# Attention output and last third of the down projection tile by tile, with first products of the next stage behind the last tile

**Profile.** How to read it: one execution, slowest core, us unless ns; L and a number is a source line. 1 busy time by engine, 2 the same in 40 slices (tenths; PEclk the granted TensorE clock), 3 DMA queues, 4 the chain that set the end, 5 groups by cost and what they waited for, 6 DMA issues and landing times. The chain is left out here.

```text
span 2432.8 us, 28069 instructions
## 1 busy us (share of the span) xinstructions
PE 2062.2 (85%) x11661; PEld 1424.8 (59%) x11661; DVE 1088.8 (45%) x2069; ACT 614.1 (25%) x1150; POOL 83.5 (3%) x103
## 2 busy tenths in 40 slices
PE   4977889999989798799999989777787999577773
PEld 2455458887864465388877767666445767432331
DVE  2058364445442685634436375565245444411113
ACT  1035222223221263322223232342134221000001
POOL 0000000000000000000000000211000000000001
PEclk8899989999999899899999989999898999698886
DMA  6120122332230300223322241000110234699994
GB/s 222 35 70 1 35 70 73 109 104 70 87 104 26 112 1 1 70 70 113 104 70 95 78 173 55 2 3 22 35 52 1 87 121 156 242 346 398 400 396 178
DMA packets 146768, 266.75 MB, mean 110 GB/s; under 512 B 6696, under 2 KB 69391, under 8 KB 146447
## 3 DMA queue, kind: packets, MB, share of 16 engines
q1 hardware_dynamic: 140302, 241.85, 28.5%
q0 software_dynamic: 3456, 12.58, 1.4%
q10 hardware_dynamic: 2880, 10.49, 1.1%
HBM read 250.22 MB, written 18.87 MB: 111 GB/s over the span
## 5 line engine op out<-in xcount | busy, mean ns | idle before, releaser
L235 PE MATMUL ps<-arena 64*64 64x64 f32 (+10 forms) x6136 | 871.4, 362 | 156.1 <-DMA arena<-in_moe_w_gu 53.5
L235 PEld LDWEIGHTS ps<-arena 64*64 64x64 f32 (+2 forms) x6136 | 458.6, 153 | 542.0 <-issue 397.2
L245 PE MATMUL ps<-arena 128*128 128x128 f32 (+2 forms) x1181 | 185.6, 308 | 144.6 <-DVE arena L881 38.2
L245 PEld LDWEIGHTS ps<-arena 128*128 128x128 f32 (+2 forms) x1181 | 148.3, 157 | 199.6 <-issue 84.0
L370 DVE TENSOR_SCALAR arena<-arena 128x1024 int32<-128x1024 int32 (+1 forms) x212 | 143.5, 677 | 153.1 <-PE ps L241 92.3
L239 PE MATMUL ps<-HTr,WH0r 128*128 128x512 f32 x416 | 165.1, 397 | 3.9 <-ACT T16r L377 3.9
L239 PE MATMUL ps<-HTr,WH1r 128*128 128x512 f32 x416 | 165.0, 397 | 3.9 <-ACT T16r L377 3.9
L377 ACT ACTIVATE WH1r<-arena 128x1024 fp32r<-128x1024 f32 x86 | 91.5, 1064 | 226.9 <-DVE slot1r L373 93.7
L377 ACT ACTIVATE WH0r<-arena 128x1024 fp32r<-128x1024 f32 x84 | 89.3, 1063 | 214.1 <-DVE slot0r L373 76.2
L241 PE MATMUL ps<-T16r,WH1r 128*128 128x512 f32 x352 | 139.2, 396 | 0.0
L241 PE MATMUL ps<-T16r,WH0r 128*128 128x512 f32 x352 | 139.2, 395 | 0.0
(11 more groups left out here) (346 smaller groups left out, 2800.9 us busy)
## 6 DMA issues: line engine op xcount, KB each, us to landing
arena<-in_moe_w_gu SPq DMA_DIRECT2D x32, 2048.0 KB, 16.8
arena<-in_w_gate_up SPq DMA_DIRECT2D x44, 1024.0 KB, 7.6
arena<-in_moe_w_down SPq DMA_DIRECT2D x32, 1024.0 KB, 14.9
arena<-in_w_down SPq DMA_DIRECT2D x8, 2048.0 KB, 7.9
arena<-in_w_in SPq DMA_DIRECT2D x7, 2048.0 KB, 15.9
arena<-in_w_in SPq DMA_DIRECT2D x9, 1024.0 KB, 5.4
arena<-in_w_o SPq DMA_DIRECT2D x4, 2048.0 KB, 8.4
y_scr<-arena ACTq DMA_DIRECT2D x16, 512.0 KB, 7.0
```

The lines of the kernel that those rows point to most:

```text
L235: return e.matmul(o, l, r, start=start, stop=stop, skip_group_check=True)
L245: return e.transpose(o, i, ident[0:n, 0:n])
```

**Starting point.**

- median of 3 runs: 2440.76 us (2436.75 to 2444.39)
- the profiled execution: 2434.64 us, its span 2432.8 us
- granted TensorE clock, mean over the span: 0.931
- DVE, ACT, POOL busy: 1088.8, 614.1, 83.5 us
- DMA: 266.75 MB, mean 110 GB/s

**Task.**

```python
for i in range(DEPTH):
    h = rms_norm(x, g_mix_pre[i])
    proj = h @ w_in[i]                      # queries, keys, values, memory queries: 1408 columns
    tok = mixer_a(...) if i == 0 else mixer_b(...)   # banded, or full with normed and rotated heads
    mkv = mem_n @ w_mem_kv[i]               # keys and values of 256 memory tokens
    mo = memory_attention(qm, km, vm)
    o = jnp.concatenate([tok, mo], axis=-1) @ w_o[i]
    x = x + rms_norm(o, g_mix_post[i])
    h = rms_norm(x, g_ffn_pre[i])
    gu = h @ w_gate_up[i]
    f = (jax.nn.silu(gu[..., :D_FF]) * gu[..., D_FF:]) @ w_down[i]    # D_FF = 2816
    x = x + rms_norm(f, g_ffn_post[i])
```

**Modification.**

- **Attention output:** tile outside, column half inside. The split of the first gate weights moves ahead of the stage's own steps on DVE and ACT.
- **First gate chunk:** its four banks are computed in two halves of 256 tokens. Three banks' first halves follow the turn of tile 2, then come the turn of tile 3, the fourth bank's first half, and the four second halves once tile 3 is split. Mask and subtraction of a tile now follow the scaling of the next tile instead of preceding it.
- **Start of down:** the first two parts of the activation are split in gate chunk 3, their high half into ROW; the post-norm row's load moves to down's fourth part. Down begins with these two parts for all four tiles.
- **Last third of down:** tile by tile, in the order (i, h) = (0,0) (1,0) (0,1) (1,1) (2,0) (2,1), turn 0, (3,0), turn 1, (3,1). For l = 0 one bank of the next memory product follows, with turn 2 in it, and then turn 3 and the projection. For l = 1 turn 2, the first 256 tokens of columns 12 and 13, turn 3; the second 256 tokens open `p_columns`. The split for the z columns is done tile by tile in the chain; its low halves lie over operands of down and wait for the last bank. The first z weights' high half gets a place of its own (ZW, over the memory input).
- **Projection of l = 1:** waits for each tile separately; the key turns of memory half 0 and the `p_prepare` of earlier tiles come between tiles; the second memory bank follows the last tile; its key turns go into attention before units 3 and 6. The keys get a buffer of their own (KMH). The third projection weight goes into T16 instead of a ring slot, after the last square of down.
- **Memory keys of l = 0:** splits wait for their own bank alone; ACT moves all four turns.

```diff
         def load(e, j):
+            if j == T16J:
+                e.wait_ge(*a_post["dn", 0, "x", 3])
+                e.dma_start(jobs[j][0][0](T16f), jobs[j][0][1]).then_inc(*d_t16.up(j))
+                return
...
+        def p_qkv_second(e):
+            for i in range(NT):
+                e.wait_ge(*v_post["dn", 0, "out", i, 1])
+                for c in range(3):
+                    if i == 0:
+                        loaded(e, QKVJ(1, c))
+                    p_qkv_bank(e, 1, i, c)
+                if i < 2:
+                    p_mkv_turn(e, 1, 0, i)
+                if i:
+                    p_prepare(e, 1, 0, i - 1)
...
+            p_mkv_bank(e, 1, 1)
+            slot_done[T16J] = slot_done[MKV(1)]
+            p_prepare(e, 1, 0, 3)
...
+        MEM_AT = {3: (1, 0), 6: (1, 1)}
+        def made_ready(e, l, n, prepare, memory):
+            for g, i in prepared_before(n):
+                prepare(e, l, g, i)
+            if l == 1 and n in MEM_AT:
+                memory(e, 1, *MEM_AT[n])
...
         def v_post_step(e, tag, i):
+            late = tag == ("dn", 1)
...
-            if i:
+            if late and i == 3:
+                v_post_low(e, tag, 0)
+            elif i:
                 v_post_out(e, tag, i - 1, 0)
...
+            if late and i == 3:
+                v_post_low(e, tag, 1)
+                v_post_out(e, tag, i - 1, 0)
...
-            if i and z["split"]:
-                e.wait_ge(*vec.last)
-                v_split(e, (T16f, T16r), (HTf, HTr), tile_of(i - 1), *tag, i - 1)
-            if i < NT:
                 e.wait_ge(*g_pow[(*tag, "x", i)])
...
                 e.tensor_scalar(z["scr"](i), X[:, i], RS2[:, c], None, ALU.mult).then_inc(*v_post.up(*tag, "normed", i))
+            if i and z["split"]:
+                e.wait_ge(*vec.last)
+                v_post_high(e, tag, i - 1)
+                if not late or i >= 3:
+                    e.wait_ge(*vec.last)
+                    v_post_low(e, tag, i - 1)
...
         def p_wo(e, l):
-            for h in range(2):
-                loaded(e, WOJ(l, h))
-                w = slot_w(512)(slot(WOJ(l, h)))
-                for i in range(NT):
+            for i in range(NT):
+                for h in range(2):
...
+                if i:
+                    p_post_turn(e, tag, i - 1)
...
         def p_gate_up(e, l):
+            halved(e, tag, 1)
+            first = [(q, j) for q in range(2) for j in range(2)]
+            for q, j in first:
+                if (q, j) == first[-1]:
+                    p_post_turn(e, tag, 3)
+                p_gate_bank(e, l, 0, q, j, slice(0, 256))
+            halved(e, tag, 3)
+            for q, j in first:
+                p_gate_bank(e, l, 0, q, j, slice(256, 512))
...
         def v_gate_up(e, l):
+                if c == 3:
+                    e.wait_ge(*vec.last)
+                    v_split(e, (ROW, ROWr), FTc[0], chunk(0), "f", l, 0)
...
         def p_down(e, l):
+            for i, h in ((0, 0), (1, 0), (0, 1), (1, 1), (2, 0), (2, 1), (3, 0), (3, 1)):
+                if (i, h) == (3, 0):
+                    p_post_turn(e, tag, 0)
+                if (i, h) == (3, 1):
+                    p_post_turn(e, tag, 1)
+                part(4 + h, i, range(16, 22)).then_inc(*p_post.up(*tag, "bank", h, i))
+            if l == 0:
+                p_mkv_bank(e, 1, 0, lambda k: p_post_turn(e, tag, 2) if k == 2 else None)
+                p_post_turn(e, tag, 3)
+            else:
+                p_post_turn(e, tag, 2, sideb)
+                e.wait_ge(*a_half["w", ZJ[0], 1024])
+                halved(e, tag, 1)
+                for c in (12, 13):
+                    p_column_bank(e, c, slice(0, 256))
+                p_post_turn(e, tag, 3, sideb)
...
         def p_columns(e):
+            halved(e, ("dn", 1), 3)
+            for c in (12, 13):
+                p_column_bank(e, c, slice(256, 512))
...
-                    e.wait_ge(*v_post["dn", 1, "end"])
+                    e.wait_ge(*v_post["dn", 1, "sum", 3])
                     e.dma_start(x_scr.rearrange("(i p) d -> p i d", p=P), X).then_inc(*d_xio.up("out"))
```

More of the change, by code:

```diff
@@ L404, in p_mkv_layer, with p_mkv_bank @@
-        def p_mkv_layer(e, l):
+        KM = place("KM", U0 + 15872, 512).rearrange("p (i m) -> p i m", i=2)
+        HALVES = [(i, hp) for i in range(2) for hp in range(2)]
+        def p_mkv_bank(e, l, i, between=lambda k: None):
             loaded(e, MKV(l))
             w = slot_w(512)(slot(MKV(l)))
[L407 to L413, removed]
-            slot_done[MKV(l)] = (p_mkv, ("mkv", l, 1))
[L415 to L434, removed]
@@ new lines, in p_mkv_bank, with a_mkv_bank @@
+            bk = bank(e, ("mkv", l, i), a_mkv, ("vm", l, i))
+            for k in range(8):
+                between(k)
+                t = mm(e, bk, MEMT[:, k, i * P:(i + 1) * P], w[:, k, :], k == 0, k == 7)
+            t.then_inc(*p_mkv.up("mkv", l, i))
+            slot_done[MKV(l)] = (p_mkv, ("mkv", l, 1))
+        def a_mkv_bank(e, l, i):
+            e.wait_ge(*p_mkv["mkv", l, i])
+            bk = held("mkv", l, i)
+            e.activation(KM[:, i, :], bk[:, 0:256], ACT.Copy).then_inc(*a_mkv.up("km", l, i))
+            e.activation(VM[:, i, :], bk[:, 256:512], ACT.Copy).then_inc(*a_mkv.up("vm", l, i))
@@ new lines, in p_mkv_turn, with a_mkv_turn @@
+        def p_mkv_turn(e, l, i, hp):
+            bk = bank(e, ("kms", l, i, hp), a_mkv, ("kms", l, i, hp))
+            e.wait_ge(*v_mkv["split", l, i, hp])
+            for x in range(4):
+                t = tr(e, bk[:, x * P:(x + 1) * P], KMH[:, x * P:(x + 1) * P])
+            t.then_inc(*p_mkv.up("kms", l, i, hp))
+        def a_mkv_turn(e, l, i, hp):
+            e.wait_ge(*p_mkv["kms", l, i, hp])
+            e.activation(KMS[:, :, 2 * hp:2 * hp + 2, i * P:(i + 1) * P], held("kms", l, i, hp).rearrange(
+                "p (v h q) -> p v h q", v=2, h=2), ACT.Copy).then_inc(*a_mkv.up("kms", l, i, hp))
@@ L2476, in vector @@
                 v_norm_tile(e, "mem", i)
+            for i, hp in HALVES:
+                v_mkv_split(e, 0, i, hp)
             for l in range(2):
-                v_mkv_layer(e, l)
                 if l == 0:
@@ L2511, in scalar @@
                 a_norm_tile(e, "mem", i)
+            for i in range(2):
+                a_mkv_bank(e, 0, i)
+            for i, hp in HALVES:
+                a_mkv_turn(e, 0, i, hp)
             for l in range(2):
-                a_mkv_layer(e, l)
                 if l == 0:
```

402 lines of the change are left out of this document (210 added, 192 removed).

**Outcome.** Faster: a run takes 3.1% less time than it did.

The changed kernel takes **2364.48 us** (median of 4 runs, 2361.32 to 2365.21) beside 2438.76 for the kernel before on the same chip: a ratio of 0.969, 95% interval 0.9669 to 0.9711. The forecast was 2374, its range 2358 to 2402. The profiled execution took 2361.32 us, its span 2359.4; the span is 73.4 us shorter than before, where the prediction's sum says 66.6. The other 2.9 us between forecast and median are the step from the profiled execution to the median: 6.1 in the forecast, 3.2 here.

What follows compares the result with a forecast made beforehand. TensorE, busy 85% of the span, was taken to bound the kernel through its work and standstills. Gains 25.2 + 13.4 + 28.0 - 3.0 + 2 + 1 = 66.6 us off 2434.6 gave 2368.0, median about 2374; range 2358 to 2402.

Steps and rivals of the forecast that it cites:

- Output and first gate chunk: Attention output to first gate chunk, both layers: waits of 13.8 us and slow products go; gain 12.6 a layer, 25.2.
- the price of the half products: Products over 256 tokens: 0.13 us each, from attention scores; 192 replacing 96 whole ones add 2.7 us.
- Start of down: Down's start, both layers: wait of 4.02 us and slow products go, 96 products in 22.3; gain 6.7 each, 13.4.
- Down's last third: Layer 0's down to layer 1's first scores, 164.7 us: turns' waits, memory bank, key turns, transposes, slow products; gain 28.0.
- the key turns, the transposes and the slow products: Within down's last third to first scores: gains of 7.7 us, 1.7 us and 4 us.
- Attention of layer 1: Two memory halves enter a stage with TensorE and VectorE nearly full: 1.5 us each, 3.0 loss.
- The tail: Layer 1's last third of down to first two z columns, 69.0 us: 66 to 67; gain 2, bounds -4 to 5.
- Start of the kernel: Layer 0's key turns: two waits shorten, ScalarE copies all four; gain 1 us, bounds -2 to 3.
- (a): Rival: weight loads decide 480 half products, 0.189 us instead of 0.13; 28 us more, 2402. Chance 0.08.
- (b): Rival: late projection loads are short of bandwidth, 15.9 us each; 17 us more, 2391. Chance 0.12.
- (c): Rival: TensorE stays at 1.2 GHz over products between short waits; 87 us more, 2461, slower than before. Chance 0.02.
- (d): Rival: z stage or later waits for something unmoved; layer 1 side's 20 us gain lost, 2394. Chance 0.04.

Runs made afterwards that it cites:

- the full-width run: Changed kernel with its first gate chunk at full width again, behind turn 3 and the last split: 2387.19 us, ratio 0.9783.
- the filler: Changed kernel with three useless 512-column products in TensorE's wait behind the second memory bank of layer 1: 2360.74 us, ratio 0.967.
- the moved chunk: Changed kernel with layer 1's last projection bank (tile 3, values and memory queries) behind the second memory bank, head norm not waiting for it: 2361.12 us.
- the run of the widths: Changed kernel with gate chunks 1 to 10 in products over 256 tokens in layer 0 and 128 in layer 1: 2575.24 us, one run.
- the two moves tried alone: Changed kernel with turn 3 of layer 1's tail ahead of the half columns, 2360.66 us; or with layer 1's last projection bank behind the second memory bank, 2361.12.

**Why the prediction was right.**

The gain in the span was 6.8 us larger than the sum, with misses both ways: 12.8 more than forecast, above all in the output stages (6.7), down's last third (2.2) and the start of the kernel (2.1), and 6.0 less in the attention of layer 1, the three parts of down and all that follows. That the total came so close is partly luck.

**Output and first gate chunk** was mis-sized, 15.1 and 16.8 instead of 12.6 each. The failed term is the price of the half products: 0.13, taken from attention scores, where 0.119 was measured, so 192 of them cost 0.6 us over 96 whole ones (22.82 against 22.24) and not 2.7. The rows it was taken from had the right price: the 1.22 and 2.11 us of the earlier trace rows are whole durations of eight products, with the slow start of the first and the run-out of the last in them, while behind the first the starts stand 0.12 apart at 256 columns and 0.23 at 512 in that same trace. The remaining wait (1.0 said, 1.19 found) and the cover of the last tile's chain were right, and the full-width run shows that the cover is worth about 11.2 a layer. In layer 1 the stage before was 1.84 longer than in layer 0, and that went too.

**Start of down:** 6.66 and 6.87 for the 6.7 said, 22.30 us for the 22.3; undone, it costs 6.6 and 5.8.

**Down's last third** came to 134.5 us where 136 was said. The turns' waits left 0.2 instead of 0.5, the wait of about 3 behind the second memory bank is 3.29, the clock is 1.00, and the memory bank under the head norm is worth its 7 us (7.4 when moved back). The other terms of that sum, the key turns, the transposes and the slow products, were not undone one by one.

**Attention of layer 1** was right in size for a wrong reason. From the first scores to those of the memory heads it takes 2.35 us more than before (89.34 against 86.99). With the filler, and with the moved chunk, that is 1.1: this much the two memory halves cost beside full engines, not 3.0, and 1.3 was the slow start behind the stop of 3.29, which the prediction had in its waits but gave no price. The other 1.9 fall in the memory heads, on the same instructions, and are no price of the change: the run of the widths has the same attention code and needs 26.75 us there, as the kernel before (26.74).

**The tail** is right by its number (2.5 for 2) and by its idle stretches, 3.4 and 4.2 ahead of the columns (7 said) and 4.0 between their halves (4 said), and wrong in its working. The prediction costed turn 3 at 1.1 us between the two pairs of half columns and did not ask who waits for it: VectorE did, 5.5 us. So the half columns brought nothing (whole ones give the same end), and the gain is there only with the turn first.

**Start of the kernel** gave 3.05 instead of 1. The four turns of the tokens stand 4.23 apart in both traces, and the first comes at 48.64 instead of 51.69: all of it lies in the memory part ahead of them, where VectorE no longer copies two of the four key turns. Which part of that did it was not tried.

**What followed** gave back 3.6. From the third z column to the end of the latent attention the profiles show 426.9 us before and 428.6 after, on the same code; the ten other profiles lie between 424.8 and 432.8. I take 1.7 of the 3.6 for this spread. The other 1.9 lie behind that: 560.7 us before, 562.6 after, 561.5 to 565.9 in the ten others, so it is a little longer in all of them; why was not tried. The three further parts of down took 0.6 and 0.5 us more in the two layers. With the start of down undone, 0.5 of this went in layer 0 and 0.1 in layer 1, so the early start is part of it at most; the rest was not tried.

**The rivals.** (a) falls with 0.119 a product, though the floor of 0.112 shows how near it was. (b) falls: no wait for the projection's loads. The three loads of layer 1, issued between 679.6 and 690.4 us, landed in 8.0 us (the median of the first two) and 8.2; the 15.9 was a median that took in the loads of other stages. (c) falls with clocks of 1.00 in every stretch of half products but the tail. (d): all but 3.6 us arrived.

**What to carry to other kernels.**

- Half-width products let the front half of a stage start behind the last tile at almost no price here (0.119 against 0.116); quarter-width ones would not (0.112). Measure the floor before cutting a product finer.
- Work put into a wait must not stand ahead of the instruction that ends the next wait: ask of each moved block what it now delays in its own queue, and who waits for that.
- Price a removed stop as its length plus the slow work behind it, about 2 us here for a stop of 4; but follow the gain to the end of the stage, since a later stop may lose it again.

**What the runs showed of the hardware that was not expected.**

The granted clock depends on more than the stop just before. The stretch of the memory heads (columns as in the earlier trace rows), in the kernel before and then in the changed one:

```profile
926.49:953.23 26.74, 20.98 (x177) 15.51 (x177) 18.52 (x56) 13.91 (x46) 0.00 (x0) 1.00 0.00 1
```

```profile
873.21:901.86 28.65, 22.93 (x176) 17.19 (x176) 18.68 (x57) 13.91 (x46) 0.00 (x0) 0.88 0.00 1
```

In it, the sixteen value products behind their first scores, before and after:

```profile
928.40 1.95 PE L235 MATMUL ps<-arena 128*64 128x256 f32 x16
```

```profile
875.19 3.52 PE L237 MATMUL ps<-arena 128*64 128x256 f32 x16
```

The same instructions behind the same waits (0.85 and 0.17 before, 0.86 and 0.17 after) take 1.95 us at 2.4 GHz in one (granted clock 1.00) and 3.52, almost all at 1.2 (0.54), in the other. This is 1.6 of the 1.9 us in the memory heads, whose clock as a whole is 0.88 instead of 1.00. The stretches of untouched code that differ by up to 8 us between profiles have granted clocks that differ as well (0.93 to 0.98 in the first 95 us of that code); that the clock is all of their difference is not shown, and the two slowest (432.6 and 432.8 us) had 0.95 there, more than the 0.93 of the changed kernel with its 428.6. Single moves of 3 to 5 us are thus seen in the stage, and hardly in the median of five runs: the two moves tried alone had medians within 0.5 us of each other and of the filler, which took nothing off any path.
